# Expert queries of the first 128 tokens from rows that are not yet normalised, and sums begun without clearing products

## The edit

For tile 0, in both layers, TensorE turns the residual rows `x` rather than the scaled rows `xn`. The copies out of PSUM multiply by the gain, as a feature's gain now lies along the partitions (16 more columns of parameters). The root of each token multiplies the scores as they are copied. The scaled rows are still made, for the dot products, after the copies of the turned tile. TensorE's order of products around the turn changes, and in the second layer that of VectorE's query copies. The products with zeros that cleared the two output sums (4 products a layer) go; the first product of each sum starts it instead.

```diff
             def scores_out(layer, part):
                 ...
-                nc.scalar.activation(kept, keyed, ACT.Copy).then_inc(scores_ready, 1)
+                if PARTS[part][1] == 0:
+                    act.wait_ge(xn_done, step(3 + 2 * layer, 0))
+                    nc.scalar.activation(kept, keyed, ACT.Copy, scale=rinv[:, 0:1]).then_inc(scores_ready, 1)
+                else:
+                    nc.scalar.activation(kept, keyed, ACT.Copy).then_inc(scores_ready, 1)
...
             act.wait_ge(x_added, 3)
+            turned_out(2, 0, PF_FFN)
             norm(3, 0)
-            turned_out(2, 0, None)
...
             act.wait_ge(x_added, 7)
+            turned_out(4, 0, PF_FFN + KC)
             norm(5, 0)
-            turned_out(4, 0, None)
...
-                                      start=False, stop=False, skip_group_check=True)
+                                      start=(e == 0 and unit % PEER_HEADS == 0), stop=False,
+                                      skip_group_check=True)
...
-                    if n == CLEAR_AT:
-                        turned_in((2, 4)[layer], 1)
-                        clear(1)
...
-            late(0, range(3))
+            late(0, range(1))
             pe.wait_ge(x_added, 3)
-            pe.wait_ge(xn_done, step(3, 0))
-            turn(2, 0, xn)
+            turn(2, 0, x)
+            late(0, range(1, 2), range(0, 5))
             turned_in(2, 0)
             query_part(0, 0, 0)
             query_part(0, 0, 1)
             keys(0, 0)
-            late(0, range(3, 4))
+            late(0, range(1, 2), range(5, KC))
+            late(0, range(2, 4))
             late(1, range(4))
             late(2, range(4))
             query_part(0, 1, 2)
             query_part(0, 1, 3)
-            clear(0)
             keys(0, 1)
             peer(0)
...
-            for j in range(3):
-                tile_queries(psD[:, 0:512], 1, 0, j)
+            tile_queries(psD[:, 0:512], 1, 0, 0, 0, 5)
             pe.wait_ge(x_added, 7)
-            pe.wait_ge(xn_done, step(5, 0))
-            turn(4, 0, xn)
-            tile_queries(psD[:, 0:512], 1, 0, 3)
+            turn(4, 0, x)
+            tile_queries(psD[:, 0:512], 1, 0, 0, 5, KC)
             turned_in(4, 0)
             query_part(1, 0, 0)
             query_part(1, 0, 1)
             keys(1, 0)
+            for j in range(1, 4):
+                tile_queries(psD[:, 0:512], 1, 0, j)
...
             attend(1)
             pe.wait_ge(att2_copied, 16)
             pe.wait_ge(scores_ready, NPARTS + 2)
-            clear(0)
             peer(1)
...
+                elif n in (2, 4):
+                    gains = pf[:, gain + 4:gain + 8].unsqueeze(2).to_broadcast([P, 4, P])
+                    last = nc.vector.tensor_tensor(into[:, 4:8, to], src[:, 4:8], gains, ALU.mult)
...
                 residual(1 + layer, 0)
+                turned_out((2, 4)[layer], 0, PF_FFN + KC * layer)
                 norm(3 + 2 * layer, 0, 2 + layer, xn)
-                turned_out((2, 4)[layer], 0, None)
-                if layer:
-                    queries2_out(1, 0, psD)
                 scores_of(0)
                 ...
                 first_experts(0)
                 if layer:
-                    queries2_out(1, 1, psD)
+                    queries2_out(1, 0, psD)
                 first_experts(1)
                 first_largest()
+                if layer:
+                    queries2_out(1, 1, psD)
```

More of the change, by code:

```diff
@@ L71 @@
 PF_NORM, PF_CONV, PF_ATT, PF_POOL, PF_BG, PF_CW = 0, 8, 16, 24, 28, 44
-PF_ALL = 68
+PF_FFN = 68
+PF_ALL = 84
 C_ID, C_INV, C_IOTA = 0, 128, 1152
@@ L98 @@
 SCORES_OUT_AT = {at_groups[-1] + 3: part for part, at_groups in PART_SLOTS.items()}
-RESIDUAL_AT, ROOT_AT, SCALED_AT, TURN_AT, TURNED_ACT_AT, TURNED_DVE_AT, CLEAR_AT = 29, 31, 33, 36, 37, 37, 40
+RESIDUAL_AT, ROOT_AT, SCALED_AT, TURN_AT, TURNED_ACT_AT, TURNED_DVE_AT = 29, 31, 33, 36, 37, 37
 TURN2_AT, TURNED2_AT, KV2_AT, KV2_OUT_AT, Q2_AT, Q2_OUT_AT = 83, 85, (86, 87, 89, 90), 92, ((94, 96, 98, 100), (103, 105, 107)), 101
@@ L299, in build @@
         prob2 = at(27904, 3, 2, BIAS2)
-        zeros = at(29952, P)
         x_loaded = [sem(f"x_loaded{t}") for t in range(TILES)]
@@ L310, in build @@
         pads_zero = sem("pads_zero")
-        zeros_ready = sem("zeros_ready")
         rows_done = sem("rows_done")
@@ L1116, in near, with late @@
                 last.then_inc(near_done, 1)
-            def late(i, ms):
+            def late(i, ms, ks=range(KC)):
                 for m in ms:
-                    for k in range(KC):
+                    for k in ks:
                         last = mm(late_columns(i)[:, m], late_w[i][:, k, m * P:(m + 1) * P], hT[:, k, P:SEQ],
@@ L1173, in keys @@
                 last.then_inc(keys_done, 1)
[L1175 to L1179, removed]
             def tile_keys(t, c, first=0, end=KC):
@@ L1561, in _ @@
                     row_max(i, u)
-            nc.vector.memset(zeros, 0.0).then_inc(zeros_ready, 1)
             attended(PAIRS1 - 1, psB)
@@ L1952 @@
     arrays["pf"] = np.concatenate([feature_columns(raw(n)) for n in (
-        "norm_gain", "conv_norm_g_2", "attn_norm_g_2", "pool_scale", "b_gate", "conv_w_2")], axis=1)
+        "norm_gain", "conv_norm_g_2", "attn_norm_g_2", "pool_scale", "b_gate", "conv_w_2", "ffn_norm_g_2")], axis=1)
     arrays["const"] = constants()
```

## What the kernel has to compute

```python
def _rmsnorm_2(x, g):
    xf = x.astype(jnp.float32)
    y = xf * lax.rsqrt(jnp.mean(xf * xf, axis=-1, keepdims=True) + RMS_EPS)
    return (y * g.astype(jnp.float32)).astype(x.dtype)

def _peer(xn, w_q, subkeys, u_tab, v_tab):
    ...
    q = (t @ w_q).reshape(n_tok, PEER_HEADS, 2, SUB_DIM)
    sc = jnp.einsum("thpd,hpnd->thpn", q, subkeys).astype(jnp.float32)
    sv, si = lax.top_k(sc, PEER_TOPK)
    ...
    top_v, pos = lax.top_k(cand, PEER_TOPK)
    idx = jnp.take_along_axis(cidx, pos, axis=-1)
    g = jax.nn.softmax(top_v, axis=-1)
    ...
        u = jnp.take(u_tab, ic, axis=0)
        h = jnp.einsum("cd,ced->ce", xc, u)
        a = gc.astype(xc.dtype) * jax.nn.gelu(h, approximate=False)
        return jnp.einsum("ce,ced->cd", a, jnp.take(v_tab, ic, axis=0))
```

## Baseline

| what | value |
|---|---|
| time, median of 3 runs | 1858.25 us (1857.99 to 1858.6) |
| the profiled execution's own time | 1860.06 us |
| its span in the trace | 1858.2 us |
| TensorE busy (products) | 1621.2 us, 87% |
| VectorE busy | 1050.5 us, 57% |
| ScalarE busy | 555.7 us, 30% |
| gathers, share of the 16 DMA engines' span | 70.6% |
| chain that ended last, on the gathers | 41% |
| chain that ended last, on TensorE | 41% |
| ScalarE copy of one turned 128x128 chunk with a gain | 0.367 us median |

### Its profile

One profiled execution on the slowest core, in us unless ns is written; L12 is line 12 of the kernel. 1 busy time (PEld: TensorE's weight loads), 2 busy tenths in 40 slices (PEclk: granted clock), 3 DMA queues, 4 the chain that ended last, 5 costly groups with the idle time before them and its releaser, 6 DMA issues.

```text
span 1858.2 us, 19406 instructions
## 1 busy us (share of the span) xinstructions
PE 1621.2 (87%) x6414; PEld 956.8 (51%) x6414; DVE 1050.5 (57%) x2710; ACT 555.7 (30%) x1675; POOL 633.0 (34%) x532
## 2 busy tenths in 40 slices
PE   9999999999988888788888779899788888877776
PEld 7888886977443444443444236654343444422232
DVE  3112202137656766666766654766676667676664
ACT  1211000102424333333333333433334333333432
POOL 1000000003534444344554430244444444445542
PEclk9999999999999999999999999999999999999999
DMA  9544338527999999999999985899999999999996
GB/s 250 137 120 163 104 136 299 188 91 295 419 415 421 421 421 421 417 418 416 421 418 404 421 341 206 326 421 415 420 421 421 421 421 420 422 419 420 415 418 267
DMA packets 152032, 641.52 MB, mean 345 GB/s; under 512 B 9971, under 2 KB 49027, under 8 KB 86140
## 3 DMA queue, kind: packets, MB, share of 16 engines
q0 software_dynamic: 74976, 540.92, 70.6%
q1 hardware_dynamic: 76956, 99.37, 16.0%
HBM read 639.14 MB, written 1.11 MB: 345 GB/s over the span
## 4 chain that ended last, share of the span: by engine, by line
DMA 42%; PE 41%; DVE 8%; issue 5%; ACT 4%; POOL 0%; DVEq 0%; another core or an unknown queue 0%; POOLq 0%; SPq 0%; ACTq 0%
DMA arena<-in_peer_uv,arena 41%; PE ps L1277 14%; PE ps L916 7%; DVE arena L1782 4%; PE ps L939 4%; PE ps L902 2%; PE ps L964 2%; PE ps L1155 2%; PE ps L891 2%; PE ps L1211 1%; ACT arena L761 1%; ACT arena L756 1%; PE ps L1122 1%; PE ps L1114 1%; DMA wbuf<-in_w_in 1%
## 5 line engine op out<-in xcount | busy, mean ns | idle before, releaser
L1277 PE MATMUL ps<-arena 128*128 128x512 f32 x2048 | 951.6, 609 | 209.0 <-ACT arena L761 206.2
L599 POOL DMA_INDIRECT arena<-in_peer_uv,arena x512 | 621.4, 1214 | 1007.5 <-PE ps L1277 565.8
L1782 DVE CUSTOM_DVE_ANT_0 arena<-xn,arena 128x1024 f32<-128x1024 f32 x512 | 626.8, 1225 | 378.1 <-DMA arena<-in_peer_uv,arena 363.1
L1277 PEld LDWEIGHTS ps<-arena 128*128 128x128 f32 x2048 | 374.7, 192 | 726.2 <-issue 385.6
L751 ACT ACTIVATE arena<-arena 128x2 f32<-128x2 f32 x252 | 51.3, 204 | 800.8 <-DVE arena L1782 800.6
L761 ACT ACTIVATE arena<-const,arena 128x128 f32<-128x128 f32 x504 | 174.7, 393 | 8.2
L756 ACT ACTIVATE arena<-arena 128x1 f32<-128x1 f32 x504 | 121.3, 288 | 8.3
L916 PE MATMUL ps<-hT,wbuf 128*128 128x256 f32 x512 | 111.5, 379 | 0.7 <-DMA wbuf<-in_w_in 0.7
L916 PEld LDWEIGHTS ps<-hT,wbuf 128*128 128x128 f32 x512 | 96.9, 190 | 14.3 <-issue 1.1
L1155 PEld LDWEIGHTS ps<-hT,wbuf 128*128 128x128 f32 x768 | 92.8, 192 | 21.2 <-issue 21.2
L1155 PE MATMUL ps<-hT,wbuf 128*128 128x128 f32 x768 | 93.2, 275 | 0.0
(11 more groups left out here) (216 smaller groups left out, 1209.4 us busy)
## 6 DMA issues: line engine op xcount, KB each, us to landing
wbuf<-in_w_in SPq DMA_DIRECT2D x36, 512.0 KB, 7.0
wbuf<-in_w_in SPq DMA_DIRECT2D x7, 2048.0 KB, 8.7
wbuf<-in_peer_w_q SPq DMA_DIRECT2D x6, 2048.0 KB, 21.4
arena<-in_peer_uv,arena POOLq DMA_INDIRECT x512
wbuf<-in_conv_w_in SPq DMA_DIRECT2D x3, 2048.0 KB, 8.3
arena<-in_conv_w_in SPq DMA_DIRECT2D x3, 2048.0 KB, 17.7
wbuf<-in_attn_w_qkv SPq DMA_DIRECT2D x3, 2048.0 KB, 28.0
arena<-in_attn_w_o SPq DMA_DIRECT2D x3, 2048.0 KB, 15.4
```

The costliest lines, as they stand in the source:

```text
L599: pool.indirect_dma_start(ring[:, place(unit, e)], None, A["peer_uv"], bass.IndirectOffsetOnAxis(ap=expert[:, unit % 2, e:e + 1], axis=0))\
L1277: last = mm(ps[t][:, s * 512:(s + 1) * 512], diag[:, place(unit, e)], ring[:, place(unit, e), D + s * 512:D + (s + 1) * 512], start=False, ...
L1782: last = nc.vector.tensor_tensor_reduce(out=ring[:, place(unit, e), 0:D], in0=xn[:, v // PEER_HEADS], in1=ring[:, place(unit, e), 0:D], sc ...
```

## Expected

The prediction took the start of each layer's stream of gathers as the bound. First layer 3.5 us and second-layer clearing 0.5 us, its head start counted as lost, sum to 4.0 us: 1854.2 us, range 1851.6 to 1857.0.

## Timing with the edit

New time over old: 0.9972, so close to no change.

The kernel after takes 1853.29 us (median of 10 runs, 1852.83 to 1854.57), the kernel before in the same comparison 1858.48 us. The ratio is 0.9972, 95% interval 0.9964 to 0.998: 5.2 us less, between 3.7 and 6.7. The profiled execution of after took 1852.9 us, with a span of 1851.1 us.

The account below looks back on a forecast made before the run.

Parts of the forecast that it names:

- the first layer's stream: First layer: DMA engines full soon after the first gather; queries and first gathers 3.8 us earlier, layer 3.5 us shorter.
- The earlier first weighted product: First layer: first weighted product about 2.9 us earlier, 1.9 of it from the clearing products; lower end of the layer's gain.
- The third set of late columns: First layer: this set, holding back the seventh gather, comes only about 1 us earlier; six gathers keep DMA engines full.
- The second layer's head start of 4.7 us: Second layer: queries and seven gathers some 4.7 us earlier, lost as the eighth and the slots wait for tile 1's attention.
- The attention begins when it did: Second layer: tile 1's attention starts at an unchanged time, as TensorE's work ahead of it is the same.
- the rival in which this delay outweighs all gains: Second layer: reordered products delay the attention, whose row maxima gate the eighth gather; kernel ends at 1862.5 us; slower: 0.04.
- Clearing ahead of the second layer's products, 0.5 us: Second layer: removing the 1.98 us clearing at 1200.63 gains 0.5 us, as most of it hides ScalarE's first coefficients.
- The sum: Whole kernel: the gains of both layers add to 4.0 us, for a forecast of 1854.2 us.

## Looking back

### Why the prediction was right, and where its steps missed

I forecast 1854.2 us, faster by 4.0; 1853.29 us was measured, 5.2 us faster (3.7 to 6.7).

**The main cause, the first layer's stream: right.** The step said that the DMA engines are full from shortly after the first gather on, so that the layer ends earlier by what the stream begins earlier: queries 3.8 us sooner, first gather 3.8, the layer 3.5. In the traces the queries came 3.8 us sooner (415.56 to 411.78) and the first gather 3.7 (429.62 to 425.96). With this layer's part alone the kernel took 1855.16 us, 3.0 below before. In the changed kernel, with nothing but the first gather held back by 2.95 us, it took 1856.66 us: 3.4 us of the gain gone, though the first weighted product came no later. By 450 us the kernel after had moved 1.6 MB more than before, 3.7 us at 421 GB/s. The earlier first gather of the first layer is the main cause of the measured outcome.

The Trainium skill bears on the rate: "HBM Reference", section "Specifications (TRN2)", says that a core streaming alone is bounded by its 16 DMA engines, at about 425 GB/s; the trace agrees, with 421 GB/s in the full stretches.

**The earlier first weighted product (2.9 us, 1.9 of it from the clearing products): mis-sized, and no part of the gain that the runs show.** I let it set the lower end of the layer's 3.5 us. Taking out the clearing products alone brings that product about 1.0 us sooner, counted from the first gather (14.7 us after it and not 15.7), and the kernel took 1858.47 us against 1858.17. Here the DMA engines had work queued (share 1.01 from 434 to 450 us in before), so a slot freed sooner had no idle engine to fill.

**The third set of late columns "only about 1 us earlier": right.** This set, which the seventh gather waits for, ended 1.3 us earlier (435.3 against 436.6 us). The seventh gather itself came 3.1 us earlier (436.18 against 439.31), but about 2 us of that belong to the profiled execution of before, in which VectorE and GpSimd moved on only at 438.6 and 439.3. In two other kernels whose late columns stand as before it was issued at 437.17 and 437.61. The six gathers queued ahead kept the engines at 412 GB/s, as forecast.

**The second layer's head start of 4.7 us "is lost", because the eighth gather waits and the slots are freed only by the products behind the attention: right outcome, wrong reason.** The seven gathers did come 4.6 us sooner and little of it was left: with this layer's part alone the kernel took 1857.22 us against 1858.17, 0.95 us less and not separate from nothing. But had the waits been the reason, the DMA engines would have stood idle, and they moved 383 to 438 GB/s in every microsecond from the seventh gather's issue (1172.3 us) to the first product behind the attention.

A part of the loss is the place of a 2 MB weight load. Before, it ran alone ahead of the stream, and the engines idled 6 us after it; the change frees its buffer later, so after, they idle ahead of it and it runs beside the first gathers. In the 40 us from 10 us after the layer's residual sum 13.83 MB moved and not 13.56 (the latter in the trace with only the clearing products gone), 0.6 us. With seven eighths of that load left out of both kernels the difference was 0.71 MB, 1.7 us. So the displaced load accounts for about 1.1 us, and some 2.9 us of the head start are lost at the start of the stream: the next load, 2 MB of query weights, was issued 1.8 us ahead of the first gather and is now issued 3.5 us behind it, so that the engines' busy stretch begins only 2 us sooner. How the 2.9 us divide stays open.

That a later start is not swallowed by the waits was shown by holding the first load back to the first gather in the kernel before: it cost 6.1 us (1864.48 against 1858.37), where my reading would have had it cost nothing. That hold also delayed the query weights, and TensorE stood 7.06 us for them, but with the DMA engines full. The step failed since I followed the gathers and not the loads that share the DMA engines with them. "The attention begins when it did" missed too, by 0.7 us (25.9 us after the residual sum, was 25.2), and the rival in which this delay outweighs all gains did not occur.

**Clearing ahead of the second layer's products, 0.5 us: not seen.** Without them the first product came 0.7 us sooner behind the attention (1.50 and not 2.18 us after its last product). But taken out alone, all the clearing products were worth nothing that the runs can separate (ratio 1.0002, 0.9993 to 1.0011). With both layers' rows changed and the clearing kept, the kernel took 1853.92 us, 4.25 below before; the kernel after was 5.2 below. Those 0.9 us may be the clearing's or the scatter's, and stay open.

**The sum** came out near since its big term was right, and by luck the clearing's 0.5 us stood where the second layer's start gave about 0.6. Bytes moved account for 3.7 us in the first layer and 0.6 in the second, 4.3 of the 5.2; the rest is inside the interval.

### What to carry to other kernels

- Where a stretch is bound by DMA, count the bytes moved by a given moment, over all queues. Only an idle gap that shrinks is a gain; one that moves is none. Here 2.58 MB less by a given moment went with 6.1 us more at the end, and 1.3 MB less with 3.4 us.
- Before reordering work ahead of a stream, look for loads that this work frees a buffer for. A load in an idle gap cost nothing (cut to one eighth: 1858.98 against 1858.8 us); the same load held back to the first gather, with the load behind it, cost 6.1 us.
- A scale that is one number per row can be put off past linear products. It pays where the chain ahead of a saturated stream gets shorter, as in the first layer (3.0 us with this layer's part alone).

### What the runs showed of the hardware

The profiled execution of before had a stall that none of the others has. Timeline of its TensorE, then two of its windows:

```profile
1178.82 0.70 PE L1222 MATMUL ps<-arena 64*128 64x256 f32 x4 [0.58 <-DVE small L1879]
1182.26 0.82 PE L1231 MATMUL ps<-const,arena 128*128 128x128 f32 x4 [2.74 <-issue]
```

```profile
1178.00:1182.00 4.00, 0.94 (x8) 0.30 (x4) 2.03 (x12) 2.29 (x9) 3.08 (x4) 1.00 1.04 414
1184.00:1188.00 4.00, 3.08 (x18) 1.95 (x16) 2.83 (x15) 3.15 (x10) 0.00 (x0) 0.50 1.02 424
```

TensorE stood still for 2.74 us with no releaser, and then its granted clock fell to 0.50, that is 1.2 of 2.4 GHz, until about 1189 us. A packet of an instruction queue landed at 1180 us; whether it ended the stall, no run tells. The Trainium skill, "TensorE: Matmul & The Clock Gate", section "What's actually happening", says that a clock gate passes half or all of the pulses according to how busy the array has been of late; the trace agrees in order, idleness and then 0.50. The same order stands in the kernel before with the weight load held back: TensorE stood 7.06 us until 1211.06, and from 1210 to 1215 us its granted clock was 0.50, while the DMA engines moved 407 GB/s.

The ring's first product came about 5 us late for it, but the execution took only 1.6 us more than the median (1860.06 against 1858.48). The DMA engines idled for part of that time alone: 12.94 MB in the 40 us and not 13.56, which is 1.5 us. That is one execution, and the ten of this kernel scatter from 1857.77 to 1860.58 us, so the match is no proof. A trace that shows 9.7 us between the first products of the second layer (1202.45 and 1192.75) must not be read as 9.7 us of gain.
